# One test of the count of overflow blocks ahead of a loop of fourteen turns, in place of one in every turn, on five engines of a streaming encoder step

## The chip, the cores and the metric

The kernel runs on one core of a Trainium2 chip. A core has a matrix engine (TensorE, PE in the profile), a vector engine (VectorE, DVE), an engine for functions of one operand (ScalarE, ACT), a general one (GpSimd, POOL) and one that only issues transfers (SyncE, SP). Each runs an instruction stream of its own and meets the others at semaphores. The metric is the time of one execution on the device in microseconds (us); of several runs the median counts.

## What is computed

The reference is one step of a hybrid encoder layer over 512 prompt rows and 128 sample rows (640 in all, 1024 wide): a state space mixer beside chunked attention, cross-attention into a memory, and a mixture of experts. Only the last part matters here. Each row goes to two of 32 experts:

```python
def hier_moe(x, ...):
    ...
    gates = jnp.sum(jax.nn.one_hot(expert_id, N_EXPERTS, dtype=F32) * w_sel[..., None], axis=1)
    def body(acc, e):
        wg, wu, wd, ge = e
        h = jax.nn.silu(xt @ wg) * (xt @ wu)
        return acc + ge[:, None] * (h @ wd).astype(F32), None
```

All arrays are float32. The inputs are drawn once from a fixed seed.

## The kernel before

The kernel sorts the rows by expert. It has `NB_MAIN` = 17 blocks of 128 places, with 16 to 128 places for an expert depending on the block (`BLOCKS`, `TURN`), and each block gathers its rows (`rows_in`), turns them, multiplies by the experts' gate and up matrices (`gate_or_up`, L539), forms the hidden rows, multiplies by the down matrices (`down`, L551) and scatters the product to a scratch tensor in memory, `moe_scratch` (`rows_out`, L1804). The product of block 17 isn't scattered: it stays on the chip and is added by a matmul with a one-hot matrix (`last_block_rows`, L636).

Rows that find no place in their expert's share go to overflow blocks, of which there may be `NOV` = 14. The vector engine counts them while the main blocks run and puts the count into the last element of `ov_regs`. After block 17 each of the five engines reads that count into a register `nov` and runs a loop over 14 turns, and in every turn a test `v < nov` decides whether the body runs. On PE (L651), DVE (L2581), ACT (L1646) and SP (L524) it is a loop of the hardware (`Fori`), whose turn ends with an addition and a branch back. On POOL (L1817) the loop is written out by Python: 14 tests (L1818) one behind the other, each with a body of its own.

What stands behind these loops, on every engine, is the end of the program, for five tiles of 128 rows, numbered t = 0 to 4:

- POOL waits until the last scatter has landed and sets `all_stored` (L1830).
- SP then loads the two expert products of each row tile back from `moe_scratch` (L828, 1 MB each, into three buffers `yg`); loads 3 and 4 wait until `both_added` says that tiles 0 and 1 are done.
- DVE adds the first product (`first_added`, L2596), and ACT scales the second (L1659), each when the tile's load has landed.
- POOL adds the scaled second product (L1834), when both have been done.
- PE makes the last block's rows (L636, two halves of a tile, in five banks that it gets back from DVE), and DVE adds them (`last_added`, L2604). DVE's order is written out: first adds 0, 1, 2, last adds of 0, first add of 3, last adds of 1, first add of 4, last adds of 2, 3, 4.
- ACT, when it has scaled all five tiles, stores them (L1662).

Of the kernel before, what the change touches and what calls it, by code (L numbers as in the profile page):

```python
# [62 lines left out]
NOV = 14  # L63
# [142 lines left out]
def program(nc, x_t, x_rows, mem_t, mem_rows, dense_w, exp_gu, exp_dn, ck_t, cv, cmk_t, cmv, cols, k_gain, mk_gain,  # L206
# [3 lines left out]
    with ctx:  # L210
# [226 lines left out]
        def done(eng, key):  # L437

            eng.wait_ge(product_ready, NUMBER[key] + 1)
# [43 lines left out]
        def columns(k):  # L483

            experts = BLOCKS[TURN[k]]
            n = ROWS // len(experts)
            return [(first_place(k) + i, n * i, n) for i in range(len(experts))]
# [3 lines left out]
        def moe_loads(sp):  # L491

            done(sp, ("smT", NB // 2 - 1))
            sp.wait_ge(S["mk_stored"], 16)
            for n in range(3):
                sp.dma_start(gu_buf[n], exp_gu[n]).then_inc(moe[f"gu_l{n}"], 16)
                sp.dma_start(dn_buf[n], exp_dn[n]).then_inc(moe[f"dn_l{n}"], 16)
            sp.dma_start(gu_buf[3], exp_gu[3]).then_inc(moe["gu_l3"], 16)

            done(sp, ("mo", 9))  # L500
            sp.wait_ge(S["xn_stored0"], 48)
            sp.wait_ge(S["xn_stored1"], 32)
            sp.dma_start(dn_buf[3], exp_dn[3]).then_inc(moe["dn_l3"], 16)
            sp.dma_start(gu_buf[4], exp_gu[4]).then_inc(moe["gu_l4"], 16)
            sp.dma_start(dn_buf[4], exp_dn[4]).then_inc(moe["dn_l4"], 16)


            sp.wait_ge(S["tables_ready"], 1)
            for k in range(NB_MAIN):
                following = [n + RING for n, _, _ in columns(k) if n + RING < NE]  # L510
                experts = [sp.value_load(place_expert[0:1, PLACES[n]:PLACES[n] + 1], min_val=0, max_val=NE - 1) for n in following]
                if following:
                    sp.wait_ge(moe["gu_half"], 2 * k + 2)
                for n, e in zip(following, experts):
                    sp.dma_start(gu_buf[n % RING], exp_gu[bass.ds(e, 1)].rearrange("e p k n -> (e p) k n")).then_inc(moe[f"gu_l{n % RING}"], 16)
                if following:
                    sp.wait_ge(moe["dn_half"], 2 * k + 2)
                for n, e in zip(following, experts):
                    sp.dma_start(dn_buf[n % RING], exp_dn[bass.ds(e, 1)].rearrange("e p k n -> (e p) k n")).then_inc(moe[f"dn_l{n % RING}"], 16)


            sp.wait_ge(S["tables_ready"], 2)
            nov = sp.value_load(ov_regs[0:1, NOV:NOV + 1], min_val=0, max_val=NOV)
            with sp.Fori(0, NOV) as v:  # L524
                with sp.If(v < nov):
                    ex = sp.value_load(ov_regs[0:1, bass.ds(v, 1)], min_val=0, max_val=NE - 1)
                    sp.wait_ge(moe["dn_half"], 2 * NB_MAIN + 2 * v)
                    sp.dma_start(gu_buf[0], exp_gu[bass.ds(ex, 1)].rearrange("e p k n -> (e p) k n")).then_inc(moe["gu_l0"], 16)
                    sp.dma_start(dn_buf[0], exp_dn[bass.ds(ex, 1)].rearrange("e p k n -> (e p) k n")).then_inc(moe["gu_l0"], 16)

        def rows_turn(xi, src):
            for a in range(4):
                last = nc.tensor.transpose(banks[:, xi, a * P:(a + 1) * P], src[:, (4 * xi + a) * P:(4 * xi + a + 1) * P], ident)  # L533
            return last
# [25 lines left out]
        def moe_tensor(pe):  # L560
# [87 lines left out]
                HT_(k)  # L648
                DN(k)
            nov = pe.value_load(ov_regs[0:1, NOV:NOV + 1], min_val=0, max_val=NOV)  # L650
            with pe.Fori(0, NOV) as v:  # L651
                with pe.If(v < nov):
                    whole = [(0, ROWS)]
                    pe.wait_ge(moe["xg0"], 16 * ((NB_MAIN + 1) // 2) + 16 * v + 16)
                    pe.wait_ge(moe["xgT_ready"], 2 * NB_MAIN + 2 * v)
                    for xi in range(2):
                        rows_turn(xi, xg[0]).then_inc(moe["tx_done"], 1)
                    pe.wait_ge(moe["xgT_ready"], 2 * NB_MAIN + 2 * v + 2)
                    pe.wait_ge(moe["gu_l0"], 16 * GU0_LOADS + 32 * v + 32)
                    pe.wait_ge(moe["h_half"], 2 * NB_MAIN + 2 * v)  # L660
                    gate_or_up(0, xgT[0], whole, [gu_buf[0]]).then_inc(moe["gu_half"], 1)
                    gate_or_up(1, xgT[0], whole, [gu_buf[0]]).then_inc(moe["gu_half"], 1)
                    pe.wait_ge(moe["h_half"], 2 * NB_MAIN + 2 * v + 2)
                    pe.wait_ge(moe["hT_ready"], NB_MAIN + v)
                    hidden_turn().then_inc(moe["hx_done"], 1)
                    pe.wait_ge(moe["hT_ready"], NB_MAIN + v + 1)
                    pe.wait_ge(moe["ye_ready"], 2 * NB_MAIN + 2 * v)
                    for c in range(2):
                        down(c, hT_b[0], whole, [dn_buf[0]]).then_inc(moe["dn_half"], 1)
# [6 lines left out]
        def _(sp):  # L676
# [142 lines left out]


            moe_loads(sp)

            sp.wait_ge(moe["all_stored"], 1)
# [474 lines left out]
        def _(act):  # L1298
# [344 lines left out]
                    act.wait_ge(moe["dn_half"], 2 * k + c + 1)  # L1643
                    A(ye[k % 2][:, c * 512:(c + 1) * 512], banks[:, 6 + c, :], ACT.Copy).then_inc(moe["ye_ready"], 1)  # L1644
            nov = act.value_load(ov_regs[0:1, NOV:NOV + 1], min_val=0, max_val=NOV)
            with act.Fori(0, NOV) as v:  # L1646
                with act.If(v < nov):
                    act.wait_ge(moe["gu_half"], 2 * NB_MAIN + 2 * v + 1)
                    act.wait_ge(moe["h_half"], 2 * NB_MAIN + 2 * v - 1)
                    A(th_b, banks[:, 2, 0:FF], ACT.Tanh, scale=0.5).then_inc(moe["th_ready"], 1)  # L1650
                    act.wait_ge(moe["hx_done"], NB_MAIN + v + 1)
                    A(hT_b[0].rearrange("p a b -> p (a b)"), banks[:, 4, 0:2 * P], ACT.Copy).then_inc(moe["hT_ready"], 1)
                    act.wait_ge(moe["y_st1"], 16 * (NB_MAIN // 2) + 16 * v)
                    act.wait_ge(moe["dn_half"], 2 * NB_MAIN + 2 * v + 2)
                    for c in range(2):
                        A(ye[1][:, c * 512:(c + 1) * 512], banks[:, 6 + c, :], ACT.Copy).then_inc(moe["ye_ready"], 1)
# [9 lines left out]
        def _(pool):  # L1666
# [147 lines left out]
                    rows_out(k)  # L1814
            pool.wait_ge(S["tables_ready"], 2)
            nov = pool.value_load(ov_regs[0:1, NOV:NOV + 1], min_val=0, max_val=NOV)
            for v in range(NOV):  # L1817
                with pool.If(v < nov):  # L1818
                    pool.wait_ge(moe["tx_done"], 2 * NB_MAIN + 2 * v)
                    g.indirect_dma_start(xg[0], None, xn_dram.ap(),  # L1820
                                         bass.IndirectOffsetOnAxis(tok_idx[:, NB_MAIN + v:NB_MAIN + v + 1], 0),
                                         bounds_check=T - 1, oob_is_err=False).then_inc(moe["xg0"], 16)
                    pool.wait_ge(moe["ye_ready"], 2 * NB_MAIN + 2 * v + 2)
                    g.indirect_dma_start(moe_dram.ap(), bass.IndirectOffsetOnAxis(out_idx[:, NB_MAIN + v:NB_MAIN + v + 1], 0), ye[1], None,
                                         bounds_check=2 * T - 1, oob_is_err=False).then_inc(moe["y_st1"], 16)
                    pool.wait_ge(moe["y_st1"], 16 * (NB_MAIN // 2) + 16 * v + 16)
# [11 lines left out]
        def _(dve):  # L1838
            n_chain = [0]
            v = nc.vector  # L1840
# [737 lines left out]
                if k == 4:  # L2578
                    last_one_hots()
            nov = dve.value_load(ov_regs[0:1, NOV:NOV + 1], min_val=0, max_val=NOV)  # L2580
            with dve.Fori(0, NOV) as vv:  # L2581
                with dve.If(vv < nov):
                    dve.wait_ge(moe["gu_half"], 2 * NB_MAIN + 2 * vv)
                    dve.wait_ge(moe["tx_done"], 2 * NB_MAIN + 2 * vv + 2)
                    for xi in range(2):
                        turned_in(xi, xgT[0]).then_inc(moe["xgT_ready"], 1)
                    dve.wait_ge(moe["th_ready"], NB_MAIN + vv + 1)
                    dve.wait_ge(moe["hx_done"], NB_MAIN + vv)
                    v.scalar_tensor_tensor(h_b, th_b, 1.0, banks[:, 2, 0:FF], ALU.add, ALU.mult).then_inc(moe["h_half"], 1)
                    dve.wait_ge(moe["h_half"], 2 * NB_MAIN + 2 * vv + 1)  # L2590
                    dve.wait_ge(moe["gu_half"], 2 * NB_MAIN + 2 * vv + 2)
                    v.scalar_tensor_tensor(h_b, h_b, 0.5, banks[:, 3, 0:FF], ALU.mult, ALU.mult).then_inc(moe["h_half"], 1)
# [95 lines left out]
```

## Time and profile before

| | us |
|---|---|
| median of three runs | 990.02 |
| lowest and highest of the three | 987.21 and 990.85 |
| span of the profiled execution, which is none of the three | 987.9 |
| PE busy in it | 886.3 (90%) |
| last matmul of block 17 ends, from the span's start | about 959.7 |

The time of the profiled execution is known by its span alone, from its first to its last instruction. PE is busy for most of the span, but not at its end: the last 28 us hold the loops over overflow blocks and the additions above. In the views below an engine's name with a q stands for its sequencer, which runs branches, register operations, waits and the issue of transfers.

### The profile page before, as it was taken

Reading aid. Unit: us, or ns where it says so; the run is one execution under the profiler, and the core shown is the slowest. Engines: PE = TensorE matmul, PEld = TensorE weight load, DVE = VectorE, ACT = ScalarE, POOL = GpSimd, SP = SyncE. Lnnn points to the kernel's source line nnn. Section 1 sums busy time; section 2 is a strip of 40 time slices with the busy share of each in tenths; the row PEclk is TensorE's granted clock in tenths of the full one; section 3 lists DMA queues with packets and bytes.
Section 4 is the critical chain, followed back from the end, with each engine's and each line's share of the span. In section 5 each row is a group of like instructions: output and inputs, shape, how many; then the busy total and the mean of one; then the engine's idle time right before and its main releaser. Section 6 shows DMA issues by size and latency. Waiting matters only on the chain.

```text
span 987.9 us, 13376 instructions
## 1 busy us (share of the span) xinstructions
PE 886.3 (90%) x4972; PEld 511.4 (52%) x4972; DVE 395.0 (40%) x1068; ACT 210.8 (21%) x503; POOL 166.1 (17%) x228
## 2 busy tenths in 40 slices
PE   5999989799789998999999899999899999991954
PEld 2444446455435854455554774557765656550521
DVE  1643383854454744434343431344642211110114
ACT  1412132121433522340110421121011111110112
POOL 0132300000023731041111210000110111110004
PEclk9999999899889999999999899999899999995987
DMA  9663223435492143571631143348599999998794
GB/s 350 256 128 64 67 62 97 161 116 155 168 377 97 69 187 129 198 262 54 255 128 49 80 170 132 146 198 361 201 384 426 410 423 424 421 423 359 298 387 192
DMA packets 43999, 219.00 MB, mean 222 GB/s; under 512 B 6978, under 2 KB 13642, under 8 KB 31440
## 3 DMA queue, kind: packets, MB, share of 16 engines
q1 hardware_dynamic: 33648, 188.56, 48.9%
q0 software_dynamic: 8272, 21.72, 6.9%
q10 hardware_dynamic: 2016, 7.86, 2.0%
q8 instruction: 41, 0.67, 0.3%
q14 instruction: 22, 0.18, 0.1%
HBM read 195.36 MB, written 27.68 MB: 226 GB/s over the span
## 4 chain that ended last, share of the span: by engine, by line
PE 75%; DMA 11%; DVE 6%; ACT 2%; SPq 2%; issue 2%; POOL 0%; ACTq 0%; POOLq 0%; DVEq 0%
PE banks L839 29%; PE banks L539 10%; PE banks L1220 7%; PE banks L551 5%; DMA arena<-in_exp_dn 3%; PE banks L869 3%; DMA arena<-in_exp_gu 3%; SPq L731 2%; DMA arena<-in_ck_t 2%; DVE arena L1848 2%; PE banks L1199 1%; PE banks L533 1%; DMA arena<-in_x_t 1%; PE banks L558 1%; PE banks L1018 1%
## 5 line engine op out<-in xcount | busy, mean ns | idle before, releaser
L839 PE MATMUL banks<-arena 128*128 128x512 f32 (+1 forms) x816 | 354.3, 585 | 3.8 <-DVE arena L2267 3.0
L839 PEld LDWEIGHTS banks<-arena 128*128 128x128 f32 x816 | 152.7, 193 | 169.2 <-issue 163.5
L539 PE MATMUL banks<-arena 128*64 128x256 f32 (+2 forms) x1024 | 125.3, 400 | 28.3 <-DMA arena<-in_exp_gu 28.3
L539 PEld LDWEIGHTS banks<-arena 128*64 128x64 f32 (+2 forms) x1024 | 87.2, 146 | 71.4 <-issue 43.6
L1848 DVE TENSOR_TENSOR arena<-arena 128x16 f32<-128x16 f32 (+13 forms) x219 | 83.5, 381 | 86.0 <-ACT arena L1537 32.9
L551 PE MATMUL banks<-arena 128*64 128x512 f32 (+2 forms) x256 | 63.8, 611 | 9.6 <-ACT arena L1639 7.6
L1220 PE MATMUL banks<-arena 128*128 128x512 f32 x160 | 71.6, 597 | 0.0
L2566 DVE SCALAR_TENSOR_TENSOR arena<-arena,banks 128x256 f32<-128x256 f32 x17 | 7.2, 421 | 144.9 <-ACT arena L1634 144.9
L1678 POOL TENSOR_SCALAR arena<-arena 128x2 f32<-128x2 f32 (+5 forms) x35 | 7.7, 220 | 310.2 <-DVE arena L2041 116.7
L1804 POOL DMA_INDIRECT moe_scratch<-arena,out_idx x16 | 16.3, 1018 | 188.5 <-ACT arena L1644 188.5
L1220 PEld LDWEIGHTS banks<-arena 128*128 128x128 f32 x160 | 29.4, 190 | 33.7 <-issue 33.7
L869 PE MATMUL banks<-arena 128*128 128x512 f32 x80 | 36.5, 617 | 10.9 <-DMA arena<-in_dense_w 8.6
L551 PEld LDWEIGHTS banks<-arena 128*64 128x64 f32 (+2 forms) x256 | 20.6, 143 | 42.2 <-issue 30.8
L1447 ACT ACTIVATE arena<-banks,arena 128x128 f32<-128x128 f32 (+3 forms) x48 | 25.1, 525 | 56.8 <-DVE arena L2132 56.8
L1679 POOL TENSOR_TENSOR arena<-arena 128x2 f32<-128x2 f32 (+5 forms) x35 | 35.8, 1024 | 2.9
L2128 DVE TENSOR_REDUCE arena<-banks 128x1 f32<-128x256 f32 (+3 forms) x68 | 32.0, 471 | 8.5 <-PE banks L1247 5.2
L1644 ACT ACTIVATE arena<-banks 128x512 f32<-128x512 f32 x34 | 20.3, 597 | 56.9 <-PE banks L551 56.9
L869 PEld LDWEIGHTS banks<-arena 128*128 128x128 f32 x80 | 15.7, 199 | 30.9 <-issue 27.8
L1748 POOL TENSOR_SCALAR arena<-arena 128x128 f32<-128x128 f32 x32 | 19.8, 620 | 56.6 <-DVE arena L2143 33.6
L2127 DVE TENSOR_TENSOR banks<-banks,arena 128x128 f32<-128x128 f32 (+1 forms) x48 | 17.2, 359 | 29.5 <-PE banks L1007 21.5
L1464 ACT ACTIVATE arena<-banks 128x128 f32<-128x128 f32 (+3 forms) x48 | 20.0, 437 | 41.4 <-PE banks L1018 41.2
L1634 ACT ACTIVATE arena<-banks 128x256 f32<-128x256 f32 x17 | 6.5, 384 | 101.4 <-PE banks L539 101.4
(311 smaller groups left out, 1019.1 us busy)
## 6 DMA issues: line engine op xcount, KB each, us to landing
arena<-in_exp_gu SPq DMA_DIRECT2D x32, 2048.0 KB, 18.1
arena<-in_exp_dn SPq DMA_DIRECT2D x32, 1024.0 KB, 22.6
arena<-in_dense_w SPq DMA_DIRECT2D x14, 2048.0 KB, 10.0
arena<-in_ck_t SPq DMA_DIRECT2D x8, 1024.0 KB, 7.3
arena<-in_cv SPq DMA_DIRECT2D x8, 1024.0 KB, 6.2
arena<-in_cmk_t SPq DMA_DIRECT2D x8, 1024.0 KB, 6.9
arena<-in_cmv SPq DMA_DIRECT2D x8, 1024.0 KB, 5.3
arena<-in_x_rows SPq DMA_DIRECT2D x2, 2560.0 KB, 14.2
```

The costliest lines, as they stand in the source:

```text
L539: last = nc.tensor.matmul(banks[r0:r0 + n, 2 + half, 0:FF], x[:, k, r0:r0 + n], w[:, k, half * FF:(half + 1) * FF], start=(k == 0), stop=( ...
L551: last = nc.tensor.matmul(banks[r0:r0 + n, 6 + c, :], ht[:, f, r0:r0 + n], w[:, f, c * 512:(c + 1) * 512], start=(f == 0), stop=(f == 1))
L839: last = nc.tensor.matmul(ps[:, 0:n], lhs(i), rhs(i), start=(i == 0), stop=(i == k - 1))
L869: last = nc.tensor.matmul(ps, hT[:, k, tok(t)], w[:, k, :], start=(k == 0), stop=(k == KT - 1))
L1220: last = nc.tensor.matmul(ps, oT[:, k, tok(i // 2)], wo2[:, k, :], start=(k == 0), stop=(k == KT - 1))
L1447: ins = A(Pb[i % 3][:, c0:c0 + n], bank(key)[:, 0:n], ACT.Exp, bias=smax[:, i % 4, 2:3], accum_out=ssum[:, i % 4, j:j + 1])
L1464: A(PT[unit % 4][:, first:first + tiles, :], src, ACT.Copy).then_inc(drained[kind], 1)
L1644: A(ye[k % 2][:, c * 512:(c + 1) * 512], banks[:, 6 + c, :], ACT.Copy).then_inc(moe["ye_ready"], 1)
L1679: g.tensor_tensor(dst, mean, minus_half[:, 0:n], ALU.pow).then_inc(signal, 1)
L1748: g.tensor_scalar(inv_diag[i % 4], ident, ssum[:, i % 4, 3:4], None, ALU.mult).then_inc(S["diag_ready"], 1)
L1848: link(v.tensor_tensor(o, a, b, op))
L2128: link(v.tensor_reduce(smax[:, i % 4, j:j + 1], ps[:, 0:n], AXX, ALU.max))
```

## The change

On each engine the test moves from inside the loop to ahead of it, and it now asks whether the count is above zero. The loop, its bounds and its body stay. With a count of zero an engine branches once past the whole loop. With any other count it runs all 14 bodies.

```diff
@@ moe_loads (SP)
-            with sp.Fori(0, NOV) as v:
-                with sp.If(v < nov):
+            with sp.If(0 < nov):
+                with sp.Fori(0, NOV) as v:
@@ moe_tensor (PE)
-            with pe.Fori(0, NOV) as v:
-                with pe.If(v < nov):
+            with pe.If(0 < nov):
+                with pe.Fori(0, NOV) as v:
@@ ACT
-            with act.Fori(0, NOV) as v:
-                with act.If(v < nov):
+            with act.If(0 < nov):
+                with act.Fori(0, NOV) as v:
@@ POOL
-            for v in range(NOV):
-                with pool.If(v < nov):
+            with pool.If(0 < nov):
+                for v in range(NOV):
@@ DVE
-            with dve.Fori(0, NOV) as vv:
-                with dve.If(vv < nov):
+            with dve.If(0 < nov):
+                with dve.Fori(0, NOV) as vv:
```

The order of ACT's instructions, at the loop over overflow blocks: L1645 reads the count, L1646 is the outer and L1647 the inner of the two statements, L1656 ends the body and L1659 is the scaling of the second products (`arena` is the on-chip memory, `banks` are the matmul results).

```order
 L1645 TENSOR_LOAD ov_regs
 L1645 ISA x2
-L1646 UNCONDITIONAL_BRANCH
-L1647 COMPARE_AND_BRANCH
-L1648 ISA
+L1646 COMPARE_AND_BRANCH
+L1647 UNCONDITIONAL_BRANCH
+L1647 ISA
```

The compare that ended a turn's skipped body, inside the loop, now stands ahead of the loop's entry.

PE's instructions at the end of the same loop, with the last block's matmuls (L636) behind it:

```order
 L551 MATMUL banks<-arena 128x512 x4
-L652 UNCONDITIONAL_BRANCH
-L651 REGISTER_ALU
-L651 COMPARE_AND_BRANCH
+L652 REGISTER_ALU
+L652 COMPARE_AND_BRANCH
+L651 UNCONDITIONAL_BRANCH
 L636 MATMUL banks<-arena 128x512 x10
```

The addition and the branch back to the loop's top are now inside the tested part, so a skipped body no longer comes past them. The number of rows stays the same on PE (429), DVE, ACT and SP. On POOL 233 rows become 207: 14 tests and 14 branches become one of each, and nothing else moves.

## Rows read from the trace of the kernel before

**Rows 1.** The page: the span; then groups of work, columns line, engine, operation, names, count, busy.
```profile
span 987.9 us, 13376 instructions
...
q8 instruction: 41, 0.67, 0.3%
...
L551 PE MATMUL banks<-arena 128*64 128x512 f32 (+2 forms) x256 | 63.8, 611 | 9.6 <-ACT arena L1639 7.6
L2566 DVE SCALAR_TENSOR_TENSOR arena<-arena,banks 128x256 f32<-128x256 f32 x17 | 7.2, 421 | 144.9 <-ACT arena L1634 144.9
```

**Rows 2.** The chain of waits, 955 to 988 us: start us, length us, what.
```profile
...
960.63 0.06 ACTq L1647
...
966.63 3.24 ACT arena L1659 x3
...
970.26 2.35 POOL arena L1834
972.62 6.33 DMA arena<-moe_scratch
978.98 1.16 ACT arena L1659
```

**Rows 3.** Single lines, the loops: count, duration ns min/median/max, first and last start us.
```profile
L1647 ACTq COMPARE_BRANCH  x14: 50/50/59, 960.6 to 966.3; - x14
L651 PEldq MOVE  x15: 29/29/39, 957.9 to 967.7; - x15
L2581 DVEq MOVE  x15: 36/36/57, 954.0 to 961.0; - x15
L1818 POOLq COMPARE_BRANCH  x14: 45/45/53, 940.5 to 942.8; - x14
L524 SPq MOVE  x15: 29/29/38, 928.7 to 935.3; - x15
```

**Rows 4.** Single line L828: all five loads, then the first alone, then the fifth alone.
```profile
L828 SPq DMA_DIRECT2D arena<-moe_scratch x5: 359/382/469, 948.8 to 972.6; - x5
...
DMA to landing us min/median/max: 5.0/9.5/13.6
...
L828 SPq DMA_DIRECT2D arena<-moe_scratch x1: 382/382/382, 948.8 to 948.8; - x1
...
DMA to landing us min/median/max: 9.5/9.5/9.5
...
L828 SPq DMA_DIRECT2D arena<-moe_scratch x1: 360/360/360, 972.6 to 972.6; - x1
...
DMA to landing us min/median/max: 6.3/6.3/6.3
```

**Rows 5.** The timeline, 958 to 988 us: start us, length us, what, idle before it.
```profile
959.73 0.60 ACT L1644 ACTIVATE arena<-banks 128x512 f32<-128x512 f32 x1 [1.06 <-PE banks L551]
...
961.48 3.68 DVE L2596 SCALAR_TENSOR_TENSOR arena<-arena 128x1024 f32<-128x1024 f32 x3 [8.00 <-issue]
970.55 0.69 DVE L2604 TENSOR_TENSOR arena<-banks,arena 128x512 f32<-128x512 f32 x1 [5.40 <-PE banks L636]
...
967.93 6.96 POOL L1834 TENSOR_TENSOR arena<-arena 128x1024 f32<-128x1024 f32 x3 [19.16 <-ACT arena L1659]
980.34 2.35 POOL L1834 TENSOR_TENSOR arena<-arena 128x1024 f32<-128x1024 f32 x1 [1.32 <-DVE arena L2596]
...
968.40 11.03 PE L636 MATMUL banks<-arena 128*128 128x512 f32 x18 [8.73 <-issue]
```

**Rows 6.** Single lines L2196 and L1736 over the whole span, then the timeline at 345 us.
```profile
L2196 DVE TENSOR_TENSOR arena<-arena x10: 680/761/1295, 322.4 to 454.5; 128x512 f32<-128x512 f32 x10
...
L1736 POOL TENSOR_TENSOR arena<-arena x8: 722/1052/1057, 315.1 to 366.2; 128x256 f32<-128x256 f32 x8
...
345.25 1.04 POOL L1735 TENSOR_TENSOR arena<-arena 128x512 f32<-128x512 f32 x1
...
345.54 1.29 DVE L2196 TENSOR_TENSOR arena<-arena 128x512 f32<-128x512 f32 x1
```

## Prediction

> **What bounds the kernel now.** I read the page first, for one question: does any turn of the loops run its body? PE's down matmuls (L551) are 256, which is 32 experts x 2 halves x 2 parts, each shown as two instructions; an overflow block would add 8. DVE's L2566 ran 17 times, once for each main block [rows 1]. So the count is zero, all 14 turns of all five loops skip their bodies, and the change can only touch what the tests and turns cost.
>
> Then the chain of waits at the end. The reader is to see that after ACT's last copy of block 17 (959.73 to 960.33 [rows 5]) nothing moves until ACT's first scaling at 966.63: the chain runs through the loop's own branches [rows 2]. From there it is ACT (scaling), POOL (add), the fourth and fifth loads of SP, and so on to the end. Of five loops that are empty, the one on ACT stands on the path. The single lines show why the others, taken alone, do not: SP's ends at 935.7 and POOL's at 942.8, both ahead of the first load at 948.8; DVE's ends at about 961.4, which matters little, since POOL's first add waits for ACT until 967.93; PE's ends at about 968 and lets L636 begin at 968.40 [rows 3 to 5].
>
> Last the loads, to see what is late next. The first load was issued at 948.8 and took 9.5, so tile 0 landed at 958.3, before any loop was over. Of the five, the third took longest, 13.6; two issues of 0.4 to 0.5 lie between it and the first, so tile 2 landed at about 963.3, and tile 1 between them, at about 960.9 [rows 4].
>
> **The change part by part.** *ACT.* The first compare of the loop ran at 960.63 and the first scaling began at 966.63 [rows 2]: 14 turns in 6.0 us, 0.43 a turn, of which a compare is 0.05 and most is the gap behind each branch [rows 3]. Removed are all turns; added is one compare with its gap, which stands where the loop was entered, some 0.1 earlier. I put the first scaling at 960.7, behind the copy that ends at 960.3; tile 0 landed 2.4 earlier, so it does not wait. ACT gains 5.9. The price of a turn can be had from a page too: the Trainium skill, "Advanced Engine Details and Errata", section Control Flow Timing, gives about 108 ns for a compare and branch. By that page 14 turns of two compares would be 3.0 us, an estimate, and the sum would be half as large; the rows have the turns themselves and decide against it.
>
> *DVE.* The first adds began at 961.48, behind DVE's loop [rows 5]. Three of them take 3.68, so about 1.28 one alone. Without the loop, tile 0 is added from 958.4 to 959.6, tile 1 from 960.9 to 962.2, and tile 2 is ready at 963.4. If only ACT's loop went, tile 0's first add would end at 962.8 and POOL's first add wait 0.8 for it. So DVE's part is a cover of 0.8, not a gain of its own.
>
> *PE.* L636 began at 968.40 and DVE's first last add at 970.55 [rows 5]. Since DVE must do tile 0's last adds ahead of tile 3's first add, a PE that still began at 968.4 would hold DVE until 972.9, while tile 3 will land at 969.4 (below): 2 to 3.5 us would be given back. With the loop gone PE begins at about 959.8, right behind block 17, and has both halves of tile 0 done long before DVE asks for them. PE's part is cover too.
>
> *POOL and SP.* Their loops ended 5.8 us and 13 us ahead of what they wait for (the last scatter, just before the first load at 948.8) [rows 3, 4]. Nothing is gained; if POOL's one long branch were dear, it has over 8 us (940.5 to 948.6) to hide in.
>
> *What the earlier start collides with.* Before, DVE's first adds of tiles 0 to 2 were over at 965.2 and POOL's adds began at 967.93 [rows 5], so these never met. Now they do, and both read two operands from the on-chip memory. The nearest rows are in the mixer. DVE's L2196, two such operands, takes 0.68 at its least; the one that started at 345.54 while POOL's L1735 ran until 346.29 took 1.29, that is, it ended 0.54 behind L1735. POOL's L1736 takes 0.72 at its least and 1.05 in the middle [rows 6]. I read: one waits for the other to end, and a waiting DVE goes ahead of POOL's next. For a row of 1024 DVE then ends 1.07 behind POOL's add (twice the 0.54), and POOL's add 2.2 behind DVE's (2.35 alone [rows 5], less what overlaps).
>
> The walk, then:
> - Add 0 begins at 962.0, held 0.2 by DVE's tile 1, and ends at 964.4.
> - DVE's tile 2 waits for that and ends at 965.5; POOL's add 1 waits for DVE and ends at 967.7 (without this collision at 966.7).
> - SP issues load 3 at 964.4, before 970.3. The least of the five loads, 5.0, is this one, which had the queues to itself; it lands at 969.4.
> - Load 4 goes at 967.7, before 972.6. It took 6.3, behind a load that was issued 2.3 earlier; now the distance is 3.3. The 1.3 above the lone 5.0 is queueing, and shrinks by 1.0: it lands at 973.0. The ends are 972.7 (5.0) and 974.0 (6.3).
> - Add 2 runs from 967.7 to 970.0 and holds DVE's tile 3 until 971.0; add 3 follows, 971.1 to 973.5; DVE's tile 4, landed at 973.0, waits for it and ends at 974.5; add 4 runs from 974.6 to 976.95.
>
> Before, add 4 ran from 980.34 to 982.7 [rows 5]. Behind it stand DVE's last two adds, the last store and the end of the program, the same in both. **The sum** is 982.7 - 976.95 = 5.75, which I round to 5.7. Its ends: 6.0 where POOL and DVE do not hold each other (load 4 then keeps its 2.3 and 6.3, lands at 973.0, add 4 ends at 976.7); 5.0 where they do and load 4 takes 6.3 all the same. A choice of POOL ahead of a waiting DVE gives 5.5, inside both.
>
> The profiled execution would go from 987.9 to 982.2. It stands 2.1 below the median of the three runs, which spread over 3.6; I carry the difference over, not the ratio: 990.02 - 5.7 = 984.3. A measurement of this kernel tells about 0.5% from no change, here 4.95 us, so the gain is just over that.
>
> **The rivals.**
> - *What comes next eats more.* DVE and POOL hold each other at every tile and load 4 keeps 6.3 or more: a gain of 4.6 to 5.0, 985.0 to 985.4. For it speaks that each add in the walk meets a first add; against it, that a load issued later has emptier queues.
> - *The branch lands on code that is not there.* ACT's one branch, at 960.6, goes to code that is not on the engine, and ACT waits for one packet of it. The profile has 41 such packets of 16 KB in one queue, 0.3% of 16 engines' span [rows 1], so 1.2 us each, as the lower price; the upper is the lone load's 5.0 [rows 4]. With 3 us between them, the gain is 2.7 and the time 987.3. Against it: the old loop branched over nearly the same body on ACT 14 times with no compare out of line (50 to 59 ns) [rows 3], and the new target is three instructions further. POOL's branch is far longer than before, and hidden. The Trainium skill, "Runtime: NRT & Kernel Launch", section Instruction fetch mechanics, has the rule that goes with this case: a taken branch whose target lies outside the two pages of code at hand stops the engine until the page is fetched; no row here shows such a stop.
> - *The turns stay.* If the loop still turned 14 times the time would stay at 990.0. The order of instructions speaks against it: the compare stands ahead of the entry.
> - *Slower: the count is not zero.* From a count of 1 on, the new form runs all 14 bodies where the old ran one. Each loads 3 MB of expert weights; at the 1 MB in 5.0 us of the lone load that is some 15 us a body, and 13 bodies too many are near 200 us: about 1185. The counts in the trace exclude it for these inputs [rows 1].
>
> **How the numbers follow.** Forecast (gain 5.3 to 6.0): 0.75. What comes next eats more: 0.14. Code not there: 0.07. Turns stay: 0.02. Count not zero: 0.01. The last 0.01 is left to what I have not thought of, on the slow side. The three runs spread by 3.6, so a median moves by about 1.5 either way. The forecast stands 0.8 beyond the 0.5% line, which it crosses about 7 or 8 times in 10; the second case about 5 times in 10; together with a little from the third, 0.64 for faster by over 0.5%, 0.33 within it, 0.03 slower, from the last two cases and the scatter. The range takes 984.3 less 0.3 and less two such moves, 981.0, up to the third case, 987.3; outside it are the last cases and the far ends of the scatter.
>
> **What would show it.** Right: ACT's L1646 and L1647 have a few sequencer instructions in place of 14 turns, L1659 begins within half a us of the last L1644, L636 right behind the last L551, loads 3 and 4 about 6 and 5 us earlier, the last L1834 ends near 977. The collision shows as a second L2596 or L1834 that takes longer than 1.28 or 2.35. Wrong: a gap ahead of L1659 that no load explains (code), a fifth load of over 6.3, or a chain that comes to the end from PE or from POOL's final drain in place of the last add.

## The result

The change ran in 983.1 us (median of four runs, 982.75 to 986.83) beside 990.4 us for the kernel before: a ratio of 0.9939, interval 0.9918 to 0.9961, so 3.9 to 8.1 us less. The forecast was 984.3, and faster.

From the page after, the span and the busy time of each engine in us, with its number of instructions; below it the second of these lines before:

```profile
span 981.0 us, 13139 instructions
...
PE 886.1 (90%) x4972; PEld 511.4 (52%) x4972; DVE 398.6 (41%) x1068; ACT 210.9 (21%) x503; POOL 167.0 (17%) x228
```

```profile
PE 886.3 (90%) x4972; PEld 511.4 (52%) x4972; DVE 395.0 (40%) x1068; ACT 210.8 (21%) x503; POOL 166.1 (17%) x228
```

Every engine has as many instructions of work as before; 237 instructions fewer are left, and those are the sequencers'. L2566 still ran 17 times: the count of overflow blocks is zero. DVE's busy time grew by 3.6 us. The rows further down show where 2.1 of it lie; another 1.2 are L1848's (83.5 and 84.7 us), which no hunk of the change touches.

Single lines of the trace after, three of the five tests, which answer to [rows 3] (count, duration ns, first and last start us):

```profile
L1646 ACTq COMPARE_BRANCH  x1: 50/50/50, 959.3 to 959.3; - x1
L651 PEldq COMPARE_BRANCH  x1: 234/234/234, 956.6 to 956.6; - x1
L2581 DVEq COMPARE_BRANCH  x1: 72/72/72, 954.4 to 954.4; - x1
```

One compare on each engine, no turns; POOL's L1817 and SP's L524 ran one each too, of 53 and 55 ns. What follows them is seen in the timeline of the trace after, 956 to 981 us (start us, length us, what, idle before it), which answers to [rows 5]:

```profile
958.55 0.60 ACT L1644 ACTIVATE arena<-banks 128x512 f32<-128x512 f32 x1 [1.06 <-PE banks L551]
959.49 2.19 ACT L1659 ACTIVATE arena<-arena 128x1024 f32<-128x1024 f32 x2 [0.34 <-issue]
...
957.02 1.28 DVE L2596 SCALAR_TENSOR_TENSOR arena<-arena 128x1024 f32<-128x1024 f32 x1 [3.14 <-DMA arena<-moe_scratch]
...
962.03 2.20 DVE L2596 SCALAR_TENSOR_TENSOR arena<-arena 128x1024 f32<-128x1024 f32 x1 [1.17 <-DMA arena<-moe_scratch]
...
967.93 1.88 DVE L2596 SCALAR_TENSOR_TENSOR arena<-arena 128x1024 f32<-128x1024 f32 x1 [2.51 <-DMA arena<-moe_scratch]
...
960.79 7.94 POOL L1834 TENSOR_TENSOR arena<-arena 128x1024 f32<-128x1024 f32 x3 [13.26 <-ACT arena L1659]
...
973.40 2.35 POOL L1834 TENSOR_TENSOR arena<-arena 128x1024 f32<-128x1024 f32 x1 [1.16 <-DVE arena L2596]
...
958.41 4.56 PE L636 MATMUL banks<-arena 128*128 128x512 f32 x10
```

Single line L2596 of the trace before:

```profile
L2596 DVE SCALAR_TENSOR_TENSOR arena<-arena x5: 1279/1284/1286, 961.5 to 979.0; 128x1024 f32<-128x1024 f32 x5
```

ACT's first scaling stands 0.34 us behind its last copy, where it stood 6.31 behind it. DVE's first adds now start when their loads land, PE's L636 runs without a pause behind block 17, and POOL's adds of tiles 0 to 2 take 7.94 together where they took 6.96. DVE's first add of tile 2 takes 2.20 and that of tile 3 takes 1.88; before, all five took 1.28. These are the holds that the prediction spoke of. The five first adds sum to 8.5 us where they summed to 6.4, which is 2.1 of DVE's 3.6.

The two traces can't be laid one on the other by their clock. The last L1644 ended at 960.3 before and at 959.2 after, and nothing of the change lies ahead of it on the path. So from here on a stretch is measured: **from the end of the last L1644 to the end of the last L1834.** It was 22.4 us (960.3 to 982.7, [rows 5]) and is 16.6 us (959.15 to 975.75): 5.8 less. The rest of the difference of the spans, 1.2 us, lies ahead of that point.

### The profile page after: what moved, and what is told of

The parts are those of the page before. It is cut to its first block, busy times and chain, and to the rows that moved or that the text cites. A ratio compares the mean times of both kernels' runs of the same rounds, so it can differ in the third digit from the quotient of the medians.

```text
span 981.0 us, 13139 instructions
## 1 busy us (share of the span) xinstructions
PE 886.1 (90%) x4972; PEld 511.4 (52%) x4972; DVE 398.6 (41%) x1068; ACT 210.9 (21%) x503; POOL 167.0 (17%) x228
## 4 chain that ended last, share of the span: by engine, by line
PE 76%; DMA 10%; DVE 6%; SPq 2%; ACT 2%; issue 1%; POOL 1%; POOLq 0%; DVEq 0%; ACTq 0%
PE banks L839 29%; PE banks L539 11%; PE banks L1220 7%; DMA arena<-in_exp_gu 5%; PE banks L551 5%; PE banks L869 3%; SPq L731 2%; DVE arena L1848 2%; DMA arena<-in_ck_t 2%; PE banks L1199 2%; PE banks L533 1%; PE banks L558 1%; DMA arena<-in_x_t 1%; PE banks L956 1%; PE banks L1018 1%
## 5 line engine op out<-in xcount | busy, mean ns | idle before, releaser
L1848 DVE TENSOR_TENSOR arena<-arena 128x16 f32<-128x16 f32 (+13 forms) x219 | 84.7, 387 | 85.9 <-ACT arena L1537 32.9
L2566 DVE SCALAR_TENSOR_TENSOR arena<-arena,banks 128x256 f32<-128x256 f32 x17 | 7.2, 421 | 144.6 <-ACT arena L1634 144.6
L1644 ACT ACTIVATE arena<-banks 128x512 f32<-128x512 f32 x34 | 20.3, 597 | 55.3 <-PE banks L551 55.3
L1748 POOL TENSOR_SCALAR arena<-arena 128x128 f32<-128x128 f32 x32 | 19.8, 620 | 55.1 <-DVE arena L2143 32.1
```

What stands on the lines that cost most here:

```text
L1748: g.tensor_scalar(inv_diag[i % 4], ident, ssum[:, i % 4, 3:4], None, ALU.mult).then_inc(S["diag_ready"], 1)
L1848: link(v.tensor_tensor(o, a, b, op))
```

## The experiments

The table has every run with its stretch, and with the starts of DVE's first L2596 and PE's first L636, counted from the end of the last L1644 (us; a minus stands for an earlier start). Times of the whole kernel are ratios to the kernel before, with their interval. In e10 POOL adds one tile alone, so the stretch has no counterpart there.

| run | turns left on | first L2596 | first L636 | stretch | ratio |
|---|---|---|---|---|---|
| before | all | 1.2 | 8.1 | 22.4 | 1 |
| e1, before again | all | 2.7 | 8.1 | 22.2 | 0.9989 (0.9975 to 1.0004) |
| e4 | ACT | -2.7 | -0.7 | 22.1 | 0.9997 (0.9985 to 1.0009) |
| e2 | PE, DVE, POOL, SP | 2.7 | 8.1 | 20.0 | 0.9966 (0.9951 to 0.9981) |
| e3 | DVE, POOL, SP | 2.7 | -0.7 | 20.0 | 0.9956 (0.9934 to 0.9977) |
| e5 | PE, POOL, SP | -2.9 | 8.2 | 19.8 | 0.9968 (0.9951 to 0.9984) |
| e6 | POOL, SP | -3.0 | -0.7 | 16.6 | 0.9948 (0.9919 to 0.9977) |
| the change | none | -2.1 | -0.7 | 16.6 | 0.9939 (0.9918 to 0.9961) |
| e11, the change again | none | -2.7 | -0.7 | 16.6 | 0.9916 (0.9899 to 0.9933) |
| e8, 28 turns on ACT | all | 2.7 | 8.1 | 28.2 | 1.0067 (1.0048 to 1.0085) |
| e7, one operand | none | -2.6 | -0.7 | 15.3 | 0.9921 (0.9896 to 0.9946) |
| e9, five buffers | none | -2.8 | -0.7 | 16.2 | 0.9923 (0.9907 to 0.9940) |
| e10, adds on DVE | none | -2.9 | -0.7 | | 0.9894 (0.9877 to 0.9910) |

### Once more the kernel before, and the change

No edit in either run.

> The kernel before, once more, for a second trace of it. From the end of block 17's last copy (the last L1644) to the end of the last L1834 it took 22.4 us in the first trace and 16.6 in that of the change. If these two stretches differ by the change alone, this run has 22.4 again, within 0.3. The time ahead of that copy differed by 1.2 us between the two traces (960.3 and 959.2). Theory: that is scatter between executions, and the copy here may end anywhere between 958 and 962. Rival: the change also shortens what comes ahead; then the copy ends at 960.3 or later here, and below 959.5 wherever all loops are shortened.

> The change once more, beside the two above on the same chip, for a second trace of it: 16.6 us from the last L1644 to the end of the last L1834 within 0.1, 0.994 of the time before; the time ahead of the last L1644, which was 959.2 in the first trace, anywhere between 958 and 962.

The stretches came out as 22.2 and 16.6, as expected. The last L1644 ended at 960.1 with the kernel before and at 961.8 with the change; in the thirteen traces it ends between 958.9 and 962.6, with the turns (960.3, 960.1, and 962.0 in e8) as without (959.2, 961.8, 960.0 in e7). So the 1.2 us ahead of it in the first pair are scatter, and the gain that can be shown in the traces is 5.6 to 5.8. The ratio of e11 was a miss: 0.994 had been expected, and it is 0.9916, 6.6 to 10.0 us less by its interval, which lies above the 5.6 to 5.8. Behind the last L1834 all four traces have the same 5.2 us to the end of the span, so no place in the traces was found for the rest, and it stays open.

The run brought out one thing that the first trace hid. DVE's first adds of the kernel before began 2.7 us behind the last L1644, not 1.2. The first trace has, in its timeline at 956 us,

```profile
956.03 3.64 PE L551 MATMUL banks<-arena 128*32 128x512 f32 x32 [2.06 <-DMA arena<-in_exp_dn]
```

and this run, in its groups of work from 940 to 963 us (busy, mean ns, idle before):

```profile
L551 PE MATMUL banks<-arena 128*32 128x512 f32 x32 | 3.6, 595 | 0.5 <-ACT arena L1639 0.5
```

In the first, block 17's down matmuls waited 2.06 for their weights; here for 0.5, and not for weights. DVE enters its loop ahead of those matmuls, so with them 1.6 us earlier its loop ends 1.6 later behind them. e2, e3 and e8 have 2.7 as well: the trace that the prediction was made from was the exception.

### ACT's test alone, and all tests but ACT's

```diff
 e2
-            with act.Fori(0, NOV) as v:
-                with act.If(v < nov):
+            with act.If(0 < nov):
+                with act.Fori(0, NOV) as v:
```

e4 has the other four hunks of the change and not this one.

> Only ACT's test is moved; PE, DVE, POOL and SP keep their 14 turns. Theory (ACT's loop is on the path, the loops of PE and DVE are covers that must go with it): PE begins L636 some 8 us behind the last L1644 as before, DVE's last adds of tile 0 wait for that, and the first add of tile 3 stands behind them; from the last L1644 to the end of the last L1834 19.7 us, a gain of 2.7 of the 5.8. Rival A (ACT's loop is the whole gain): 16.6 us, gain 5.8. Rival B (the gain needs all loops): 22.4, no gain.

> The tests of PE, DVE, POOL and SP are moved; ACT keeps its 14 turns. Theory: ACT's first scaling still begins 6.3 us behind the last L1644 and everything behind it stands as before, 22.4 us to the end of the last L1834, no gain. One part of it is open: in the trace before, the fifth load took 6.3 us while a packet of code (16 KB) came in at about 974.6, which the trace of the change does not have; if that packet comes from PE's loop and delays the load, it is gone here, and the stretch is 21.2, a gain of 1.2. Rival (each loop's end counts by itself): a gain of 2 or more.

With ACT alone the stretch is 20.0, near the 19.7 of the theory (though e3, below, shows that PE, on which the theory rests, isn't what sets it): 2.1 to 2.3 of the 5.6 to 5.8. With all but ACT it is 22.1, no gain. Neither ACT's loop alone nor the others without it make the change. The fifth load took 5.2 in e4 and 4.9 to 5.2 in every other trace with three buffers; the 6.3 of the first one [rows 4], with its packet of code at 974.6, came once. That the packet made it longer isn't shown: in e5 a like packet came in at 973.0, in the last half us of the fifth load, which took 5.1. The 6.3 was worth little: in e1, with 5.2, the stretch is 0.2 shorter, since DVE's first add of tile 4 then waits for POOL's add 3 instead.

How DVE and POOL hold each other is plainest in e2, where DVE's three first adds stand in a row just where POOL wants to begin. Its timeline:

```profile
964.93 5.76 DVE L2596 SCALAR_TENSOR_TENSOR arena<-arena 128x1024 f32<-128x1024 f32 x3 [7.99 <-issue]
...
966.30 8.90 POOL L1834 TENSOR_TENSOR arena<-arena 128x1024 f32<-128x1024 f32 x3 [16.39 <-DVE arena L2596]
```

Three first adds take 5.76, and took 3.68 [rows 5]; POOL's three take 8.90 in place of 6.96. One by one, counted from the end of the last L1644: DVE's second ends at 5.21, POOL's first at 7.40, DVE's third at 8.48, POOL's second at 10.68. The one that waits goes next, even ahead of the other's own next operation, and the distances, 1.08 for DVE behind POOL and 2.19 and 2.20 for POOL behind DVE, are the 1.07 and 2.2 that the prediction worked out from POOL's lone add and the mixer [rows 5, 6].

### PE's and DVE's parts

e3 has the hunks of ACT and PE, e5 those of ACT and DVE, e6 those of ACT, DVE and PE.

> ACT's and PE's tests are moved; DVE, POOL and SP keep their turns. Theory: PE no longer holds DVE, but DVE's first adds begin some 1.2 us behind the last L1644, all three in a row, where POOL's first add wants to run; 18.4 us from the last L1644 to the end of the last L1834, a gain of 4.0. Rival A (ACT's loop is the whole gain, or ACT's and PE's): 16.6. Rival C (PE's part is nothing): 19.7 as with ACT alone.

> ACT's and DVE's tests are moved; PE, POOL and SP keep their turns. With ACT and PE moved the stretch from the last L1644 to the end of the last L1834 was 20.0 us, the same as with ACT alone, so PE's loop costs nothing while DVE's stands. Theory (DVE must do tile 0's last adds ahead of tile 3's first add, and a late PE holds it there): PE begins at 8.1, DVE's first add of tile 3 comes at 12.5 in place of 8.8, 19.6 us in all. Rival: PE's loop is harmless by itself, only DVE's was the cover: 16.6 us as in the change.

> ACT's, DVE's and PE's tests are moved; POOL and SP keep their turns. Theory: nothing waits for POOL's and SP's loops; 16.6 us from the last L1644 to the end of the last L1834, within 0.3, as in the change. Rival: POOL's 14 tests still hold the last scatter's wait or SP's loads; the loads from the scratch tensor are issued later than 11.6 us ahead of the last L1644 and the stretch is 18 us or more.

e3 was a miss: 20.0 in place of 18.4. While DVE's loop stands, PE's costs nothing, because POOL's late adds let load 3 go so late (issued at 7.4, landed at 12.2) that a PE that starts at 8.1 is nearly in time: DVE's first add of tile 3 begins at 12.5 in e2 and at 12.2 in e3, and POOL's add of tile 2, which ends at 13.0 in both, holds it until 14.1 in both. So e2 came near its 19.7 by luck: its theory had PE as what holds the chain, and without PE's turns the stretch is the same. e5 came out as the theory had it, 19.8. In its timeline:

```profile
971.30 0.69 DVE L2604 TENSOR_TENSOR arena<-banks,arena 128x512 f32<-128x512 f32 x1 [5.26 <-PE banks L636]
972.93 0.69 DVE L2604 TENSOR_TENSOR arena<-banks,arena 128x512 f32<-128x512 f32 x1 [0.95 <-PE banks L636]
973.54 1.27 DVE L2596 SCALAR_TENSOR_TENSOR arena<-arena 128x1024 f32<-128x1024 f32 x1
```

DVE waits for PE twice, and the first add of tile 3 stands right behind, without a wait of its own: its load had landed 3.8 us earlier (issued 4.0 behind the last L1644, 4.7 to landing, and the add at 12.6).

Part of PE's price is its clock. Two stretches, the first of e5 and the second of the change: their ends and length in us, the busy time and count of PE, PEld, DVE, ACT and POOL, then the granted clock of TensorE as a share of full speed, the share of the DMA engines and GB/s:

```profile
969.20:972.90 3.70, 3.70 (x5) 1.62 (x6) 0.69 (x1) 1.15 (x1) 1.34 (x1) 0.50 0.90 283
```

```profile
958.40:962.90 4.50, 4.50 (x14) 1.81 (x10) 2.15 (x2) 3.65 (x4) 2.11 (x1) 1.00 0.44 178
```

In e5 PE begins L636 after 8.8 us of empty turns without a matmul, and the clock granted to it is 0.50, the lower of its two levels (1.2 of 2.4 GHz). In the change L636 stands right behind block 17's matmuls, and the clock is 1.00. The fifth instruction of L636 begins 3.55 us behind the first in e5, and 1.82 behind it in the change. Tile 3's first add comes 3.8 us later in e5 than in the change (12.6 and 8.8); by these figures some 1.7 of that are the clock and 2.1 the late start, an estimate. No run has a late PE at full clock.

e6 is 16.6, the whole gain: POOL's and SP's loops are worth nothing. So of the 5.6 to 5.8 us, ACT's loop alone brings 2.1 to 2.3, and the other 3.4 come only when DVE's and PE's go too. Put back alone, DVE's turns take those 3.4 away again, and PE's take 3.2.

### The price of a turn

```diff
 e8, on the kernel before
-            with act.Fori(0, NOV) as v:
+            with act.Fori(0, 2 * NOV) as v:
```

> The kernel before with 28 empty turns on ACT alone in place of 14. Theory: a turn costs ACT 0.435 us and ACT is on the path; the first scaling begins 12.4 us behind the last L1644 in place of 6.3, and the last L1834 ends at 28.3 in place of 22.2 to 22.4. Rival (the loads, POOL or DVE set the time and ACT's loop only fills it): less than 3 us longer.

The first scaling began at 12.4, the stretch is 28.2, and the whole is 6.6 us longer by its ratio (4.8 to 8.4). Fourteen turns cost ACT 6.1 us, 0.436 each, and on this path they count nearly in full: the stretch is 6.0 longer than in e1.

### DVE's first adds with one operand from the matmul banks

```diff
 e7, on the change
-                v.scalar_tensor_tensor(xr[:, t, :], yg[t % 3][:, 0, :], w12[:, 0, t:t + 1], xr[:, t, :], ALU.mult, ALU.add
...
+                dve.wait_ge(moe["hT_ready"], NB_MAIN)
+                for c in range(2):
+                    cols = slice(c * 512, (c + 1) * 512)
+                    ins = v.scalar_tensor_tensor(xr[:, t, cols], banks[:, 4, :], w12[:, 0, t:t + 1], yg[t % 3][:, 0, cols], ALU.mult, ALU.add)
...
```

> The change, with DVE's first adds reading one operand from the matmul banks (bank 4) in place of the residual rows, in two halves of 512: what it adds is not the residual, and the output is not the reference's. Theory (a DVE operation with two operands from the on-chip memory and an add of POOL hold each other): no add of POOL takes more than 2.4 us, no first add more than 1.5, and the last L1834 ends 15.4 us behind the last L1644 in place of 16.6. Rival (POOL's second add takes 3.3 us because adds follow one another without a pause, or because ACT runs beside them): it still takes 3.3 and the stretch stays 16.6.

Single lines of this run (duration ns min/median/max), and POOL's of the change:

```profile
L2599 DVE SCALAR_TENSOR_TENSOR arena<-banks,arena x10: 741/746/751, 957.4 to 972.1; 128x512 f32<-128x512 f32 x10
L1834 POOL TENSOR_TENSOR arena<-arena x5: 2329/2350/2361, 961.6 to 972.9; 128x1024 f32<-128x1024 f32 x5
```

```profile
L1834 POOL TENSOR_TENSOR arena<-arena x5: 2336/2350/3320, 960.8 to 973.4; 128x1024 f32<-128x1024 f32 x5
```

No add of either engine is longer than alone (DVE's first one, which meets no add of POOL, takes 0.75 a half too), though they run side by side as before, and the stretch is 15.3 where 15.4 was expected. The longer adds come from two operands of DVE in the on-chip memory, and cost the change 1.3 us. The halves are not what frees them: the mixer's L2196, of 512 too but with two such operands, was held [rows 6]. POOL's adds that follow one another without a pause are not the cause.

### A version that goes further

```diff
 e9, on the change
-        yg = [at(R, 2, D), at(R + 2 * D, 2, D), dn_buf[2]]
+        yg = [at(R, 2, D), at(R + 2 * D, 2, D), dn_buf[2], at(HT, 2, D), at(HT + 2 * D, 2, D)]
...
-                if t >= 3:
-                    sp.wait_ge(moe["both_added"], t - 2)
+                if t == 3:
+                    sp.wait_ge(moe["tx_done"], 2 * NB_MAIN)
+                if t == 4:
+                    sp.wait_ge(moe["gu_half"], 2 * NB_MAIN)
...
 e10, on e9
...
+            def second_added(t):
+                dve.wait_ge(moe["first_added"], t + 1)
+                v.scalar_tensor_tensor(xr[:, t, :], yg[t][:, 1, :], w12[:, 1, t:t + 1], xr[:, t, :], ALU.mult, ALU.add
+                                       ).then_inc(moe["both_added"], 1)
...
```

In e10 ACT scales and POOL adds tile 2 alone, and the order of DVE's adds is written out anew: second adds right behind their first adds, the last adds of tiles 0 and 1 ahead of the first add of tile 3, and those of 3 and 4 at the end. What is left out of both is the semaphores that go with the new buffers and adds, and that order.

> The change, with five buffers for the two products in place of three, so that loads 3 and 4 are issued behind the first three without waiting for POOL's adds. Theory (by now POOL's five adds and DVE's first adds, which hold each other, set the end, and the two late loads only partly): loads 3 and 4 land about 5.4 and 7.9 us behind the last L1644 in place of 8.8 and 12.3, but the last L1834 ends at 16.2 in place of 16.6. Rival (the loads set the end): the last L1834 ends at 13.5 or earlier, POOL's adds in a row.

> Five buffers as in the run before, and DVE makes the second adds too, by one operation in place of ACT's scaling and POOL's add, for all tiles but tile 2. Theory (DVE's 1.28 us for a second add that meets nobody beats 2.35 on POOL that do): POOL has one add left, DVE works without a pause and ends its last add of tile 4 15.7 us behind the last L1644 in place of 17.9, and the execution ends 2.2 to 2.8 us earlier than that of the change. Rival (DVE has become the bound by as much as POOL was): 17.5 or later, no gain.

With five buffers the loads landed at 4.9 and 7.3, early as expected, and the stretch fell by 0.4 only, to 16.2: three of POOL's five adds then took 3.3. Loads were no longer the bound; the holds were. e10 takes POOL off the path. Its first add of tile 0 in the timeline, and its second adds (L2605) as a single line:

```profile
955.97 1.29 DVE L2600 SCALAR_TENSOR_TENSOR arena<-arena 128x1024 f32<-128x1024 f32 x1 [2.39 <-DMA arena<-moe_scratch]
```

```profile
L2605 DVE SCALAR_TENSOR_TENSOR arena<-arena x4: 1285/1285/1285, 957.3 to 969.7; 128x1024 f32<-128x1024 f32 x4
```

DVE does first and second adds back to back, each at its lone price, and ends the last add of tile 4 14.5 us behind the last L1644 where the change ends it at 17.9; 15.7 had been expected. The run took 980.9 us, ratio 0.9894 (0.9877 to 0.9910), the fastest of all here that compute the whole: 8.9 to 12.2 us less than the kernel before. Against the change that ran beside it (e11, 983.7) its median is 2.8 less, where 2.2 to 2.8 had been expected, but the two intervals overlap; e9's median, 984.4, shows no gain over the change in the whole time.

## Why the prediction was right

**The bound.** ACT's empty loop on the path: right. Its turns are 6.1 us (e8), its removal moves the first scaling from 6.3 behind the last copy to 0.34, and the other four loops without it bring nothing (e4).

**The sum.** 5.75 was worked out, 5.8 is the difference of the two stretches, and 5.6 against e1. The walk held tile by tile: counted from the last L1644, add 0 was to end at 4.1, add 1 at 7.4, add 2 at 9.7, add 3 at 13.2 and add 4 at 16.6; they ended at 4.0, 7.3, 9.6, 13.1 and 16.6. The hold between DVE and POOL, taken from two lines of the mixer, is what made it so: without it (e7) the stretch is 15.3, a gain of 7.1 where the prediction's upper end, for the same case, had 6.0. That end was 1.1 too low because it gave the fifth load 6.3. The time itself, 983.1, is 1.2 under the forecast; that is less than the 4.1 over which the four runs spread, and the interval of 3.9 to 8.1 us can't tell a gain of 5.7 from one of 4 or 8. It is the stretch that bears the sum out.

**The steps that were off.** The size of DVE's part: "a cover of 0.8, not a gain of its own" should have been 3.4 (20.0 with DVE's turns in e3, 16.6 without). Two things were missed. The first trace had DVE's loop end 1.2 us behind the last copy where 2.7 is usual, and it showed that only by a wait for weights ahead of block 17's last matmuls. And three first adds in a row collide with POOL's adds, which the prediction counted for the change and not for the cover. The expectation of e3 did count that, but still had DVE begin at 1.2; it began at 2.7, and 18.4 became 20.0. PE's part was put at "2 to 3.5 us", and is 3.2 (e5). That size was read off rows in which PE ran at half its clock (0.50 from 968.4 to 974.0 in the trace before), so it held the clock's part without naming it.

**The fifth load** was to take 5.3 where it took 6.3, a gain of 1.0 from its longer distance behind the fourth. It took 4.9 (issued 7.3, landed 12.3 behind the last copy). The 6.3 was an exception more than a queue: with the old distance of 2.3 it is 5.2 in e1 and e4 and 5.1 in e7 and e8. In the change this made no difference, since DVE's first add of tile 4 had to wait for POOL's add 3 anyway.

**The rivals.** Code that is not there did not show: ACT's compare ended at 959.36 and L1659 began at 959.49. The turns did not stay. The count was zero. What comes next ate 1.3 us (e7), which the walk held already.

## What to carry to other kernels

An empty loop costs its turns, and what that is worth is read from the engine whose loop ends the chain; the loops of the other engines may still have to go with it, since they cover the next wait and show nothing while they are left. PE came back from such a loop at half its clock (e5), so its rows behind one are read with the granted clock beside them. A gain that starts two engines earlier than before may bring operations together that never met: look in other parts of the trace for the same two kinds side by side and take the price there. And one trace is one execution; a stretch measured from a common event, in two traces of the same kernel, tells what is scatter. The gain itself holds for a count of zero; no run here has another.

## What the hardware showed that was not expected

- In these traces an add of POOL (2.35 alone) and an operation of DVE with both operands in the on-chip memory (1.28 alone) ran one after the other, but for 0.15 to 0.2 us, and the waiting one went next: DVE ended 1.08 behind POOL's end, POOL 2.2 behind DVE's (e2). With one operand in the matmul banks DVE and POOL ran side by side at their lone prices (e7). The Trainium skill, "SBUF — State Buffer", section Who interferes with whom, has the rule: a VectorE instruction with two inputs from that memory contends with a GpSimd instruction that reads it, and the contention is an exclusive lock. The traces agree.
- An empty turn cost 0.436 us on ACT, of which the compare is 0.05. In the trace before, 14 turns took about 10.4 us on PE, 7.0 on SP and 7.4 on DVE, and POOL's 14 tests, written out without a loop, took 2.4.
- POOL's final drain (an instruction at the end of its program) ended 5.0 us behind POOL's last add, and where that add was late, the drain ended the program. Single line of the change:

```profile
L210 POOLq DRAIN  x1: 7387/7387/7387, 973.4 to 973.4; - x1
```

In the change it ends at 980.8 of a span of 981.0, 1.0 behind the landing of the last store; in e10 POOL's last add is over at 964.8, the drain ends at 969.8, and the last store, landed at 976.1 of a span of 976.5, is the end.
